# Decay matrices of a gated DeltaNet from a 32-row product of split cumulative sums

## The diff under test

The inclusive cumulative sums g of the log decays are now made once per block of four windows, by a further product of `decay_unit` with the columns laid out as 4 windows x 4 roles x 8 heads. ScalarE and VectorE split them into a high and a low part, with a sign by role. VectorE spreads the result over the heads as `g_right` (zero outside a head's own rows), with `g_left` beside it. The decay product of a window then contracts over its 32 rows, and a second product, of the identity with a triangle of -2^100, is added in the same PSUM group, so that the exponential gives zero above the diagonal. GpSimd's `log_decays` and `decays_mask` are gone. The one-time `roles` runs on VectorE at the start.

```diff
+FAR_BELOW = 2.0 ** 100
...
     elif kind == "decay":
         do("act", "decay_cols", u, *args)
+        do("act", "sums_high", u, *args)
+        do("dve", "sums_rows", u, *args)
         after(1, "dve", "decay_sign", *args)
...
-        put(0, "pool", "decays_mask", v)
...
-        put(4, "pool", "log_decays", v + 1)
+        if (v + 1) % 4 == 0:
+            put(3, "dve", "sums_spread", (v + 1) // 4)
...
         for i, which in enumerate(("causal", "later", "ones")):
-            x = mm(p.result(u)[:, i * n:(i + 1) * n], B[which][:], B["zt"][:, 1, :], start=True, stop=True)
+            mm(p.result(u)[:, i * n:(i + 1) * n], B[which][:], B["zt"][:, 1, :], start=True, stop=True)
+        x = mm(p.result(u)[:, P:2 * P], B["g_rows"][:], B["causal"][:], start=True, stop=True)
         x.then_inc(S["unit"], 1)
...
     def decays(v, g):
 
-        pe.wait_ge(S["la"], 2 * v + 2)
+        pe.wait_ge(S["g_made"], v // 4 + 1)
...
-        for i in range(2):
-            x = mm(G[g][:], B["later_r"][:], four(B["la"][:, i, :, :], g), start=(i == 0), stop=(i == 1))
-        x.then_inc(S["decs"], 1)
+        of = slice(4 * 2 * V // 2 * (v % 4), 4 * 2 * V // 2 * (v % 4 + 1))
+        mm(G[g][:], B["g_left"][of, :], four(B["g_right"], g)[of], start=True, stop=False)
+        mm(G[g][:], B["ident_r"][:], over_heads(B["below"][:], 4), start=False, stop=True).then_inc(S["decs"], 1)
...
+    def sums_high(u, b):
+
+        fn(B["g_high"][:], p.result(u)[:, P:2 * P], ACT.Copy).then_inc(S["g_high"], 1)
...
+    def roles():
+
+        dve.wait_ge(S["cut"], 2)
+        ts(B["ident_r"][:], B["ident"][:], 1.0, None, ALU.mult).then_inc(S["roles"], 1)
+        ts(B["below"][:], B["causal"][:], -1.0, FAR_BELOW, ALU.add, ALU.mult).then_inc(S["roles"], 1)
+        link(nc.vector.tensor_reduce(B["head_of"][:], free_ap(B["ident"][:], 0, [[1, V], [V, P // V]]), axis=mybir.AxisListType.X, op=ALU.add))
+        link(nc.vector.tensor_reduce(B["role"][:, 4:8], free_ap(B["ident"][:], 0, [[V, 4], [4 * V, 4], [1, V]]), axis=mybir.AxisListType.XY, op=ALU.add))
...
-        link(ts(B["la_parts"][:, 0, wins, :], by_window(z(1)), 1.0, None, ALU.mult))
-        link(tt(B["la_parts"][:, 1, wins, :], by_window(z(1)), B["la_parts"][:, 0, wins, :].bitcast(F32), ALU.subtract))
+        ts(B["g_rows"][:].rearrange("p (w j c) -> p w j c", j=4, c=V), free_ap(z(1), 0, [[V, 4], [0, 4], [1, V]]), 1.0, None, ALU.mult)
...
+    def sums_rows(u, b):
+
+        dve.wait_ge(S["g_high"], b + 1)
+        if b > 0:
+            dve.wait_ge(S["g_made"], b)
+        tt(B["g_rows"][:], p.result(u)[:, P:2 * P], B["g_high"][:].bitcast(F32), ALU.subtract).then_inc(free(u), 1)
+        p.wait_taken(dve, u)
+        link(ts(B["g_rows"][:], B["g_rows"][:], B["role"][:, 1:2], None, ALU.mult))
+        link(stt(B["g_rows"][:], B["g_high"][:].bitcast(F32), B["role"][:, 0:1], B["g_rows"][:], ALU.mult, ALU.add))
+
+    def sums_spread(b):
+
+        if b > 0:
+            dve.wait_ge(S["decs"], 8 * b)
+        ts(B["g_left"][:], B["g_rows"][:], B["role"][:, 2:3], B["role"][:, 3:4], ALU.mult, ALU.add)
+        link(ts(B["g_rows"][:], B["g_rows"][:], B["role"][:, 3:4], B["role"][:, 2:3], ALU.mult, ALU.add))
+        tt(B["g_right"][:], free_ap(B["head_of"][:], 0, [[1, V], [0, P]]), over_heads(B["g_rows"][:], V), ALU.mult).then_inc(S["g_made"], 1)
...
     def blocks(v):
         dve.wait_ge(S["kk"], v + 1)
-        dve.wait_ge(S["dmask"], v + 1)
+        dve.wait_ge(S["dexp"], 2 * v + 2)
...
-    def log_decays(v):
-
-        pool.wait_ge(S["d_sign"], v // 4 + 1)
-        if v > 0:
-            pool.wait_ge(S["decs"], 2 * v)
-        for i in range(2):
-            x = tt(B["la"][:, i, :, :], over_heads(B["causal"][:], V), free_ap(B["la_parts"][:, i, v, :].bitcast(F32), 0, [[1, V], [0, P]]), ALU.mult)
-            x.then_inc(S["la"], 1)
-
-    def decays_mask(v):
-        pool.wait_ge(S["dexp"], 2 * v + 2)
-        tt(B["dec"][:], B["dec"][:], over_heads(B["causal"][:], V), ALU.mult).then_inc(S["dmask"], 1)
...
             do("dve", "bounds_end")
+            do("dve", "roles")
```

More of the change, by code:

```diff
@@ L239, in recurrence_buffers @@
             ("col", [P, 3, dm.win, V], F32), ("col0", [P, dm.win, V], F32), ("neg_b", [P, dm.win, V], F32),
-            ("la_parts", [P, 2, dm.win, V], F32R), ("norm", [P, 2, 4, Q], F32), ("nb", [P, 3, 2, V], F32),
-            ("kin", [P, 2, Q, P], F32), ("vin", [P, V, P], F32), ("kt", [P, 3, Q, P], F32), ("la", [P, 2, V, P], F32R),
+            ("norm", [P, 2, 4, Q], F32), ("nb", [P, 3, 2, V], F32),
+            ("kin", [P, 2, Q, P], F32), ("vin", [P, V, P], F32), ("kt", [P, 3, Q, P], F32),
+            ("ident_r", [P, P], F32R), ("below", [P, P], F32R), ("role", [P, 8], F32), ("head_of", [P, V], F32),
+            ("g_high", [P, P], F32R), ("g_rows", [P, P], F32), ("g_left", [P, P], F32R), ("g_right", [P, V, P], F32R),
             ("dec", [P, V, P], F32), ("ak", [P, 2, V, P], F32), ("X", small, F32), ("XI", small, F32), ("XT", small, F32), ("part", small, F32),
@@ L484 @@
         "conved", "sig_kv", "silued_kv", "chain",
-        "ba_w", "ba_taken", "d_exp", "d_sum", "d_log", "d_end", "d_sign",
+        "ba_w", "ba_taken", "d_exp", "d_sum", "d_log", "d_end", "d_sign", "roles", "g_high", "g_rows", "g_made",
         "f_rng", "f_log", "f_lg", "kp_made", "f_out", "kp_out", "v_out", "p_chain",
-        "v_in", "ssq", "normed", "scaled", "la", "decs", "dexp", "dmask", "kk", "blocks", "a_out", "x_in", "x_diag", "x_copy", "x_step",
+        "v_in", "ssq", "normed", "scaled", "decs", "dexp", "kk", "blocks", "a_out", "x_in", "x_diag", "x_copy", "x_step",
         "x_turn", "xi_out", "xt_out", "r_in", "t_in", "tk", "tv", "vt", "kt", "kS", "res", "lw", "lz", "w_ready", "t32", "r32", "r64", "r128",
@@ L819, in decays @@
     def decays(v, g):
-        pe.wait_ge(S["la"], 2 * v + 2)
+        pe.wait_ge(S["g_made"], v // 4 + 1)
         if v == 0:
-            pe.wait_ge(S["later_made"], 2)
+            pe.wait_ge(S["roles"], 3)
         if v >= 2:
@@ L1064, in decay_cols @@
         done(u)
-        fn(B["col"][:, :, 4 * b:4 * b + 4, :], p.result(u)[:, 0:12 * V].rearrange("p (i w c) -> p i w c", i=3, c=V), ACT.Exp).then_inc(free(u), 1)
+        fn(B["col"][:, :, 4 * b:4 * b + 4, :], p.result(u)[:, 0:12 * V].rearrange("p (i w c) -> p i w c", i=3, c=V), ACT.Exp)
+    def sums_high(u, b):
+        fn(B["g_high"][:], p.result(u)[:, P:2 * P], ACT.Copy).then_inc(S["g_high"], 1)
     def forget_exp(u, w):
@@ L1202, in activations @@
     return dict(w_high=w_high, w_ba_high=w_ba_high, take_ba=take_ba, softmax_exp=softmax_exp, square_h=square_h, rstd=rstd, split_h=split_h, take_kv=take_kv, sigmoid_kv=sigmoid_kv, sigmoid=sigmoid,
-                decay_exp=decay_exp, decay_log=decay_log, decay_cols=decay_cols, forget_exp=forget_exp, forget_log=forget_log,
+                decay_exp=decay_exp, decay_log=decay_log, decay_cols=decay_cols, sums_high=sums_high, forget_exp=forget_exp, forget_log=forget_log,
                 later_exp=later_exp, total_exp=total_exp, take_value=take_value, norms=norms, decays_exp=decays_exp,
@@ L1244, in clear @@
         ts(B["ones_r"][:], B["ones"][:, 0:2], 1.0, None, ALU.mult).then_inc(S["later_made"], 1)
+    def roles():
[4 more added lines that the diff above has]
+        link(nc.vector.tensor_reduce(B["role"][:, 4:8], free_ap(B["ident"][:], 0, [[V, 4], [4 * V, 4], [1, V]]), axis=mybir.AxisListType.XY, op=ALU.add))
+        role = lambda i, n=1: B["role"][:, i:i + n]
+        tt(role(0, 2), role(4, 2), role(6, 2), ALU.subtract)
+        tt(role(2), role(6), role(7), ALU.add)
+        link(tt(role(3), role(4), role(5), ALU.add))
+        dve.sem_inc(S["roles"], 1)
     def bounds_begin():
@@ L1544, in vectors @@
     return dict(clear=clear, bounds_begin=bounds_begin, bounds_end=bounds_end, add_square=add_square, scale_h=scale_h, conv=conv,
-                decay_sums=decay_sums, decay_end=decay_end, decay_sign=decay_sign, forget_range=forget_range, forget_sum=forget_sum,
+                decay_sums=decay_sums, roles=roles, sums_rows=sums_rows, sums_spread=sums_spread, decay_end=decay_end, decay_sign=decay_sign, forget_range=forget_range, forget_sum=forget_sum,
                 hgrn_state=hgrn_state, scales=scales, blocks=blocks, blocks_q=blocks_q, unit_diagonal=unit_diagonal, substitute=substitute,
@@ L1615, in decay_key @@
         tt(k, k, B["fb"][:], ALU.mult).then_inc(S["kp_made"], 1)
-    def log_decays(v):
-        pool.wait_ge(S["d_sign"], v // 4 + 1)
-        if v > 0:
-            pool.wait_ge(S["decs"], 2 * v)
-        for i in range(2):
-            x = tt(B["la"][:, i, :, :], over_heads(B["causal"][:], V), free_ap(B["la_parts"][:, i, v, :].bitcast(F32), 0, [[1, V], [0, P]]), ALU.mult)
-            x.then_inc(S["la"], 1)
-    def decays_mask(v):
-        pool.wait_ge(S["dexp"], 2 * v + 2)
-        tt(B["dec"][:], B["dec"][:], over_heads(B["causal"][:], V), ALU.mult).then_inc(S["dmask"], 1)
```

(3 more changed lines are left out.)

## The program it belongs to

```python
def masked_exp(diff, mask):
    return jnp.where(mask, jnp.exp(jnp.where(mask, diff, 0.0)), 0.0)

def gated_delta_chunked(q, k, v, log_a, beta):
    g = jnp.cumsum(log_a, axis=-1)
    g_last = g[..., -1]
    diff = g[..., :, None] - g[..., None, :]
    ...
    decay_strict = masked_exp(diff, strict)
    decay_causal = masked_exp(diff, causal)
    kb = k * beta[..., None]
    m = jnp.einsum('bhntk,bhnsk->bhnts', k, kb) * decay_strict
    ...
    sol = lax.linalg.triangular_solve(eye + m, rhs, left_side=True, lower=True, unit_diagonal=True)
    a_qk = jnp.einsum('bhntk,bhnsk->bhnts', q, kb) * decay_causal
    ...
```

## Where the time went without the edit

| what | value |
|---|---|
| median of 3 runs (lowest, highest) | 1381.11 us (1380.9, 1389.78) |
| the profiled execution's own time | 1381.31 us |
| its span, slowest core (all cores) | 1379.5 us (1360.2 to 1379.5) |
| PE busy, weight loads beside it | 1182.3 us (86%), 962.7 us (70%) |
| DVE busy | 846.6 us (61%) |
| ACT busy | 488.2 us (35%) |
| POOL busy | 276.1 us (20%) |
| GpSimd's triangle products (32) and masks (16) | 60.8 us, 38.1 us |
| VectorE's waits for the mask, in all | 1.6 us |
| VectorE's key product, one head (128 columns), mean | 342 ns |
| TensorE decay product of 512 columns, median | 394 ns |
| DMA, mean | 159 GB/s |
| granted TensorE clock, die 0 and die 1 | 0.931, 0.930 |

### One profiled run, no edit

One profiled execution on the slowest core, in us unless ns is written; L12 is line 12 of the kernel. 1 busy time (PEld: TensorE's weight loads), 2 busy tenths in 40 slices (PEclk: granted clock), 3 DMA queues, 4 the chain that ended last, 5 costly groups with the idle time before them and its releaser, 6 DMA issues. The chain is left out here.

```text
span 1379.5 us, 18032 instructions; the slowest of 8 cores (1360.2 to 1379.5 us)
## 1 busy us (share of the span) xinstructions
PE 1182.3 (86%) x6230; PEld 962.7 (70%) x6230; DVE 846.6 (61%) x2299; ACT 488.2 (35%) x1284; POOL 276.1 (20%) x182
## 2 busy tenths in 40 slices
PE   3929487989969798997889999785999997999998
PEld 1717376768858677876777777674867885888883
DVE  6459866469778576787867568673744542444231
ACT  5334323345432335533324443222433313444100
POOL 3634531212212121221212222111010002100000
PEclk9968788989999899999989999797999999999999
DMA  7988416865611765551274554128456523544630
GB/s 255 282 247 233 130 41 184 279 194 158 191 45 41 262 225 157 174 163 42 89 266 144 165 179 125 47 86 274 126 163 193 153 86 129 179 130 142 223 113 30
DMA packets 185290, 218.75 MB, mean 159 GB/s; under 512 B 56944, under 2 KB 139760, under 8 KB 185200
## 3 DMA queue, kind: packets, MB, share of 16 engines
q1 hardware_dynamic: 185200, 217.61, 50.9%
HBM read 164.89 MB, written 52.69 MB: 158 GB/s over the span
## 5 line engine op out<-in xcount | busy, mean ns | idle before, releaser
L738 PE MATMUL proj<-kept_h_high,kept_w_split 128*128 128x512 f32 x768 | 274.0, 423 | 41.0 <-ACT states_craw L1035 17.8
L741 PE MATMUL proj<-kept_w_split,kept_h_high 128*128 128x512 f32 x512 | 182.9, 424 | 32.4 <-POOL kept_w_split L1598 20.0
L738 PEld LDWEIGHTS proj<-kept_h_high,kept_w_split 128*128 128x128 f32 x768 | 154.3, 201 | 80.3 <-ACT states_craw L1035 18.7
L724 PE MATMUL proj<-kept_xr,kept_w_whole 128*128 128x256 f32 (+1 forms) x768 | 181.1, 388 | 15.1 <-PEq L2378 15.1
L724 PEld LDWEIGHTS proj<-kept_xr,kept_w_whole 128*128 128x128 f32 x768 | 144.4, 194 | 34.5 <-issue 15.3
L738 PE MATMUL proj<-kept_h_low,kept_w_split 128*128 128x512 f32 x384 | 157.6, 410 | 0.0
L741 PEld LDWEIGHTS proj<-kept_w_split,kept_h_high 128*128 128x128 f32 x512 | 103.4, 202 | 56.2 <-issue 23.4
L1608 POOL TENSOR_TENSOR states_cv<-states_cv,states_craw 128x512 f32<-128x512 f32 x48 | 72.4, 1508 | 328.1 <-ACT states_craw L1043 328.1
L1285 DVE SCALAR_TENSOR_TENSOR states_cv<-states_craw,kept_cols,states_cv 128x256 f32<-128x256 f32 x288 | 132.8, 527 | 0.0
L1282 DVE TENSOR_SCALAR states_cv<-states_craw,kept_cols 128x256 f32<-128x256 f32 x96 | 42.0, 478 | 113.4 <-DMA kv_scratch<-states_cv 102.9
L741 PE MATMUL proj<-kept_w_split,kept_h_low 128*128 128x512 f32 x256 | 105.6, 412 | 0.0
(11 more groups left out here) (269 smaller groups left out, 2106.5 us busy)
## 6 DMA issues: line engine op xcount, KB each, us to landing
kept_w_split<-split_scratch SPq DMA_DIRECT2D x60, 1024.0 KB, 8.0
kept_w_whole<-w_tiles SPq DMA_DIRECT2D x84, 512.0 KB, 4.5
split_scratch<-kept_w_split SPq DMA_DIRECT2D x20, 1024.0 KB, 11.4
kv_scratch<-states_cv SPq DMA_DIRECT2D x48, 256.0 KB, 5.5
kept_w_exact<-w_tiles SPq DMA_DIRECT2D x20, 512.0 KB, 12.7
kept_xr<-x_turned SPq DMA_DIRECT2D x16, 512.0 KB, 14.6
blocks_scratch<-windows_ak SPq DMA_DIRECT2D x16, 512.0 KB, 3.4
windows_vin<-kv_scratch SPq DMA_DIRECT2D x16, 512.0 KB, 6.9
```

The source lines that it names most:

```text
L724: x = mm(p.result(u)[:, 0:cols.stop - cols.start], w[:, at, k, :], h[:, k, cols], start=(k == 0), stop=(k == KT - 1))
L738: x = mm(p.result(u)[:, 0:cols.stop - cols.start], w[:, s, k, :], h[:, k, cols], start=start, stop=stop)
L741: x = mm(p.result(u)[:], h[:, k, at:at + P], w[:, s:s + 4, k, :], start=start, stop=stop)
```

## Forecast, written ahead of the run

The prediction took TensorE to bound the kernel, busy 248 of 276 us in the stages changed. It summed -3.9 - 4 + 2 to about -6 us, giving 1375 us, with 1365 to 1384 holding it 8 times in 10.

## Measured

The edit saved 1.0% of the run time.

The changed kernel takes 1368.65 us (median of 20 runs) against 1383.49 us for the kernel before (20 runs). The ratio is 0.9897, with a 95% interval from 0.9877 to 0.9916, which is 14.2 us of 1383.49.

A forecast was written before the change was run, and what follows sets the result against it.

The forecast's parts named there:

- without the triangle products ahead of them in GpSimd's queue, the split weights that TensorE waits for come 3.9 us earlier: GpSimd's low part of the weights, done at 163.3 us: without 3.92 us of triangle products ahead, TensorE's 20.0 us wait ends earlier.
- most of the 99 us is off the path: GpSimd's removed triangle products (60.8 us) and mask (38.1 us): mostly off the path, with an estimated 4 us coming back further on.
- TensorE's decay products stay as they are: TensorE's decay products per half: still two of 512 columns, about 0.39 us each, one now over 32 rows.
- everything added costs 2 us: Added product, ScalarE copy and VectorE spread per block, four times: charged 2 us in all, given VectorE's 76 us of slack.
- VectorE's added work, an estimated 16 us, is absorbed: VectorE's spread over eight heads with small steps: 4 us per block, 16 us in all, against 76 us slack in 276.
- The adverse case: VectorE's spread goes ahead of the convolution and later the residuals; 16 us reach the end, most gain lost, about 1393 us.
- the mask's 2.4 us out of the chain behind the exponential: Exponential-mask-key products chain: 2.4 us shorter per window, the rest hardly counts; idle work leaves 0.988 to 0.992; no chance given.

## Afterwards

### Why the prediction was right in its direction and too small

**The main cause.** The change made the kernel 14 us faster (ratio 0.9897) because GpSimd's 99 us of elementwise products had been in the way, in two forms. The larger, by TensorE's idle time: VectorE's operations were stretched while GpSimd multiplied, VectorE works in order, and so its copies between TensorE's products of the triangular solve came late. The time that VectorE's operations took above their own median while GpSimd worked was 82.7 us per core before and 50.9 after. TensorE's idle time ahead of 1060 us fell from 170.8 to 150.8 us, 12.1 of it in the waits for those copies. The smaller: GpSimd's own later work, the split weights, stood behind the products in its queue. With the products put back as idle work for which no engine waits, the lowest run took 1402.5 us against 1375.87 us for the changed kernel on the same chip.

That GpSimd's products cost time on the path is shown, since putting them back as work that nobody reads costs 23 to 33 us. How this divides between the two forms is known only roughly. With fills that read nothing in place of the idle products, TensorE's wait for the split weights was as long (20.6 and 20.8 us) and its wait for the copies nearly that of the changed kernel (27.6 against 26.2, and 41.4 with products). But in time, on cores at a clock of 0.926 or more, the fills brought back 15 of the 36 us.

**The prediction named the time as 1375 us, 6 us faster.** The direction and the range (1365 to 1384) held; the gain was 14.2 us, more than twice the forecast. It gave 0.81 to a time within 1% and 0.14 to one faster by over 1%, and the ratio of 0.9897 lies on that border (0.9877 to 0.9916). That the time still fell in the range is in part luck, since two terms of the sum were mis-sized in opposite directions.

**Step: without the triangle products ahead of them in GpSimd's queue, the split weights that TensorE waits for come 3.9 us earlier.** The mechanism held, the size on one core. TensorE's one long wait fell from 20.0 to 15.7 us on core 0, but all its waits for split weights from 19.0 to only 16.8 in the mean over cores. With the products put back the long wait was 18.4 us on core 0, against 14.5 in the changed kernel on the same chip.

**Step: most of the 99 us is off the path, since VectorE waited only 1.6 us for the mask, and an estimated 4 us come back further on.** This is the step that failed. The forecast looked for GpSimd's influence in wait rows. The waits it looked at did not shrink: VectorE's wait for the decayed keys was 50.7 us before and 53.3 after. The influence was inside VectorE's busy time, where a 14-column operation of 0.17 us took 1.79 us under a triangle product and ended with it. The row that tells it is the maximum beside the median of a group of operations (197 and 1793 ns). In place of the 4 us the traces show about 15: 12.1 us in the waits for the solve's copies and 3.2 us for the sums of the forget gate. With the products put back these two waits were 15.2 and 4.4 us longer than in the changed kernel on the same chip (means over eight cores). With fills instead of products, GpSimd was occupied as long, and only 8 of 27 us of idle time came back, so the queue that the forecast thought of is the smaller share of the idle time.

**Step: TensorE's decay products stay as they are, and everything added costs 2 us.** This term of the sum was mis-sized as well, the other way. From the first decay product of a window to the next step it is 1.63 us instead of 1.11, which is 8.3 us over 16 windows, on the engine that bounds the kernel. The prediction read each product's cost from its own 0.39 us and left out that a 32-row product now alternates with a 128-row one; with the two kinds in pairs the stretch was 1.23 us. How much of the 8.3 us reaches the end is not shown: the pairs take 6.4 us off this work, and by the cores at a clock of 0.926 or more the kernel was only 0.6 to 2.7 us faster. The two errors have opposite signs and partly cancel: 20.0 us of idle time, less 8.3 us, is 11.7 us.

**Step: VectorE's added work, an estimated 16 us, is absorbed.** It held as far as the traces show. The added operations took about 3.5 us per block (1.2 us of it the spread over eight heads), 14 us in all, and VectorE's total still fell by 19 us, because 32 us went in which GpSimd had stretched its operations. TensorE waits for them less than 0.1 us in the mean. The adverse case, in which this work reaches the end and the kernel takes 1393 us, did not come about. No run tried the added work alone, though. With the products put back the kernel was 19 to 21 us slower than before, on cores at a clock of 0.926 or more; the heavier idle products (by an estimate from 112 us against 99, 4 us) and the 8.3 us of decay products explain 12 of that, and the rest stays open.

**Rival: the mask's 2.4 us out of the chain behind the exponential.** It isn't what mattered: with idle masks and triangles on GpSimd but off that chain, TensorE's idle time was 173 to 178 us, no less than the 171 us of before. The idle products are somewhat more work than the real ones were (112 us against 99), so a small share of this rival is not excluded; the wait for the exponentials, 2 us shorter than before, did not come back with them.

### What to carry to other kernels

An engine with 20% busy time can cost time on the path, as GpSimd did here: look at the maximum beside the median of the other engine's operations, because time lost to a neighbour is booked as work and shows in no wait. Before moving elementwise work to GpSimd in order to spare VectorE, ask whether VectorE's short operations stand between TensorE's products; here an operation of 1.9 us on GpSimd cost one of VectorE 1.6 us. Where a product with few rows is added beside full ones, group the kinds: four products took 1.23 us in pairs and 1.63 us in alternation, though the kernel's time showed 0.6 to 2.7 us of the 6.4 us at most.

### What the hardware showed that was not expected

- GpSimd's fills, which read nothing, stretched none of 351 VectorE operations with two tensor inputs, while its products stretched 96 of 114. Against VectorE's TENSOR_SCALAR both did, 278 of 388 and 187 of 228. None of the reciprocals was stretched, of over 60 that overlapped the products and over 80 that overlapped the fills.
- Four fp32r products of 512 columns took 1.11 us when all were 128 rows with one stationary operand, 1.63 us with 32 and 128 rows alternating, and 1.23 us in pairs. Products of 128 rows that change the stationary operand still start 0.23 us apart.
